# Spreading the input loads of a hybrid decoder block over the units that need them

## The chip, the cores and the metric

The kernel runs on the 8 cores of one Trainium2 chip. Each core computes one of the 8 sequences of the batch, with its own copies of the weights and without any exchange between cores. The metric is the device time in microseconds (us) of the slowest core.

## The reference

One layer of a decoder block on 2048 tokens of width 1024, with 16 learned meta tokens in front (dropped from the output). Cut to what matters:

```
def mixer(xn, w_in, ...):
    h = xn @ w_in                                  # 1024 -> 2560
    b_gate, c_gate, h_a, glu_val, glu_gate = split(h)        # 512 columns each
    y_a = b_gate * causal_conv(c_gate * h_a, conv_a_w)       # 3 taps
    g   = glu_val * sigmoid(glu_gate)
    z   = causal_conv(g, conv_b_w) + conv_b_bias             # 31 taps
    y_b = silu(layer_norm(z, gain, bias))
    return concat(y_a, y_b) @ w_out

h = concat(meta, x)
h = h + rms_norm(mixer(rms_norm(h)))
f = (silu(n @ w_gate) * (n @ w_up)) @ w_down, with n = rms_norm(h)      # 1024 -> 2816 -> 1024
out = (h + rms_norm(f))[16:]
```

## The kernel before

The engines run programs of their own, in an order written out by hand, and meet at semaphores. Three stages follow each other:

1. The gated group with the 31-tap convolution. x comes in 16 tiles of 128 tokens (512 KB each). ScalarE sums the squares of a tile (`x_sq`, L571) and makes the reciprocal root (`x_rs`, L577 and L580), VectorE scales it (`x_norm`, L746), TensorE transposes it (`x_tr`, L343) and VectorE copies it to `xnT` (L756). The first four tiles are done before anything else, the others between the units. Then there are 16 *units* m: channel group cc = m % 4, token group tg = m // 4 of 512 tokens. A unit is two projections of 8 matmuls each from `xnT` with weight chunks `wb[2*cc]` (value) and `wb[2*cc+1]` (gate) (L336, tile `w_out`, where these chunks lie for the time being), a sigmoid on ScalarE (L594) and a product on VectorE (`glu`, L773) into `gt`. Units 0 to 3 do 16 meta columns as well. SyncE (SP) writes the product to a scratch in HBM (`write_g`, L300) and one unit later reads it back in four shifted pieces (`read_g`, L311, the *gather*), of which TensorE makes the convolution `conv(m - 3)` after the projections of unit m (32 matmuls, L388).
2. The 3-tap group and the layer norm, from 12 weight chunks that pass through a ring of 6 buffers (`wring`, tile `wr`, L213); then the output projection (L503).
3. The FFN, gate and up (L336 again, tile `xn2T`), then down (L541).

The loads are issued by two engines. POOL's queue: chunks 0 and 1 of `wb` at once (`load_bchunk`, L217), chunks 2 to 7 when the third tile of x has landed, then, when all of x has landed, the first six chunks of stage 2 one behind the other (`load_chunk`, L213); from the seventh on each waits for a buffer of the ring. SP's queue: the first gain, the meta tokens, tiles 0 to 3 of x, two small tables; when the second tile has landed, tiles 4 to 11 (from tile 8 on a buffer must have been given back by `x_norm`); then the writes and gathers unit by unit, and tiles 12 to 15 in unit 3. A wait on one of these engines holds everything queued behind it there.

`s_bv` and `s_bg` count value and gate projections, `s_glu` and `s_sig` the products and sigmoids. A projection waits until its PSUM bank is free: bank n % 2 for values (the product two groups ago), 2 + n % 2 for gates (the sigmoid two groups ago), where n = `group(m)` counts the meta groups too. `X_AT = {1: 1, 2: 4, 3: 8}` says at which units the tiles of a later token group are worked in: the squares in units X_AT and X_AT + 1, where one `x_rs` for four tiles follows (two table loads of ScalarE), the scaling in X_AT + 1, the transposes behind that.

Of the kernel before, what the change touches and what calls it, by code (L numbers as in the profile page):

```python
# [17 lines left out]
NMETA = 16  # L18
# [7 lines left out]
NWR = 6  # L26
NXS = 8
# [8 lines left out]
def build_nc():  # L36
# [106 lines left out]
    d_x = [sem("d_x%d" % s) for s in range(NXS)]  # L143
# [11 lines left out]
    s_bv, s_bg, s_bz = sem("s_bv"), sem("s_bg"), sem("s_bz")  # L155
# [30 lines left out]
    C_A, C_F = 0, 12  # L186
# [3 lines left out]
    def group(m):  # L190
        return 2 * m + 1 if m < 4 else m + 4
# [16 lines left out]
    def pool_prog(pool):  # L208
        def load_chunk(n):
            if n >= NWR:  # L210
                _, last_group, count = chunks[n - NWR]
                pool.wait_ge(last_group, count)
            pool.dma_start(out=wring[n % NWR][:, :, :].rearrange("p k e -> p (k e)"),  # L213
                           in_=chunks[n][0]).then_inc(d_w[n % NWR], 16)

        def load_bchunk(j):
            pool.dma_start(out=w_out[:, j, :], in_=w_in_d[12 + j // 2 + 4 * (j % 2)]).then_inc(d_wb[j], 16)  # L217

        pool.memset(ones_row, 1.0).then_inc(s_row, 1)
        load_bchunk(0)  # L220
        load_bchunk(1)
        pool.memset(ident_b[:, :], 1.0).then_inc(s_ident, 1)
        pool.wait_ge(s_ident, 1)
        pool.affine_select(out=ident_b[:, :], in_=ident_b[:, :], pattern=[[-1, 128]], compare_op=ALU.is_equal,
                           fill=0.0, base=0, channel_multiplier=1).then_inc(s_ident, 1)
        pool.memset(ones_src, 1.0 / WA).then_inc(s_ones, 1)
        for i in range(NRG):
            pool.memset(gt[i][:, 0:30], 0.0).then_inc(s_zero, 1)

        pool.wait_ge(d_x[2], 16)  # L230
        for j in range(2, 8):
            load_bchunk(j)


        pool.memset(mask[:, :], 0.0).then_inc(s_mask, 1)
        for s4 in range(4):
            pool.wait_ge(s_mask, s4 + 1)
            pool.affine_select(out=mask[:, :], in_=mask[:, :], pattern=[[-1, 32]], compare_op=ALU.not_equal, fill=1.0,
                               base=-32 * s4, channel_multiplier=1).then_inc(s_mask, 1)
        pool.wait_ge(s_mask, 5)  # L240
        pool.wait_ge(d_cw, 16)
        for cc in range(4):
            pool.tensor_tensor(out=w4[:, 4 * cc:4 * cc + 4, :, :].rearrange("p q m c -> p (q m) c"),
                               in0=mask[:, :].unsqueeze(1).broadcast_to([128, 32, 32]),
                               in1=cw[:, 32 * cc:32 * cc + 32].unsqueeze(2).broadcast_to([128, 32, 32]),
                               op=ALU.mult).then_inc(s_w4, 1)

        pool.wait_ge(d_x[NXS - 1], 32)
        for n in range(C_F + NWR):
            load_chunk(n)  # L250
            if n in (6, 8, 10, 11):

                hh = (6, 8, 10, 11).index(n)
                pool.wait_ge(s_bv, 20)
                pool.wait_ge(s_bg, 20)
                pool.dma_start(out=w_out[:, hh * 2:(hh + 1) * 2, :].rearrange("p k e -> p (k e)"),
                               in_=w_out_d[:, hh * 2 * D:(hh + 1) * 2 * D]).then_inc(d_wo, 16)
        f = 0
        for i in range(NT):

            pool.wait_ge(s_post, 2 * i + 2)
            pool.dma_start(out=h[:, i, :], in_=x_d[i * 128:(i + 1) * 128, :], accum_op=ALU.add).then_inc(d_h[i], 16)
            if i == 0:

                pool.wait_ge(s_yb, 16)
                pool.wait_ge(s_ya, 16)
            while f < (i + 1) // 2:
                pool.dma_start(out=w_down[:, f:f + 1, :], in_=w_down_v[:, f:f + 1, :]).then_inc(d_wd, 16)
                f += 1
        for n in range(C_F + NWR, len(chunks)):  # L270
            load_chunk(n)
            if n % 2 == 1 and f < NF:
                pool.dma_start(out=w_down[:, f:f + 1, :], in_=w_down_v[:, f:f + 1, :]).then_inc(d_wd, 16)
                f += 1


    def sp_prog(sp):
        def load_x(i):
            if i >= NXS:
                sp.wait_ge(s_xn, i - NXS + 2)  # L280
            sp.dma_start(out=ystage[:, i % NXS, :], in_=x_d[i * 128:(i + 1) * 128, :]).then_inc(d_x[i % NXS], 16)

        sp.dma_start(out=grow, in_=gains_d[0:1, :]).then_inc(d_ga, 16)
        sp.dma_start(out=meta_sb, in_=meta_d).then_inc(d_meta, 16)
        for i in range(4):
            load_x(i)
        sp.dma_start(out=cw[:, :], in_=cw_d).then_inc(d_cw, 16)
        sp.dma_start(out=parT[:, :, :].rearrange("p c k -> p (c k)"), in_=par_d).then_inc(d_par, 16)
        sp.wait_ge(d_x[1], 16)
        for i in range(4, 12):  # L290
            load_x(i)


        def write_g(m):
            cc, tg = m % 4, m // 4
            sp.wait_ge(s_glu, group(m) + 1)
            if m < NRG:
                sp.wait_ge(s_zero, NRG)
            c0 = 0 if tg == 0 else GOFF
            sp.dma_start(out=gd[cc, :, c0 + 512 * tg:GOFF + 512 * (tg + 1)],  # L300
                         in_=gt[m % NRG][:, c0:GOFF + 512]).then_inc(d_gw[m % NRG], 16)


        def read_g(m):
            cc, tg = m % 4, m // 4
            sp.wait_ge(d_gw[m % NRG], 16 * (m // NRG + 1))
            if m >= NRG:
                sp.wait_ge(s_bz, m - NRG + 1)
            for s4 in range(4):
                u0 = 15 + tg * 512 + s4  # L310
                sp.dma_start(out=g4[m % NRG][32 * s4:32 * s4 + 32, :, :],  # L311
                             in_=gd[cc, :, u0:u0 + G4W].rearrange("(q c) u -> c q u", q=4)).then_inc(d_g4[m % NRG], 16)

        for m in range(NU):
            write_g(m)
            if m >= 1:
                read_g(m - 1)
            if m == 3:
                for i in range(12, NT):
                    load_x(i)  # L320
        read_g(NU - 1)
        sp.wait_ge(s_xn, NT + 1)
        sp.dma_start(out=gain_a[:, :], in_=gains_d[2:3, :].partition_broadcast(128)).then_inc(d_ga, 16)
        sp.dma_start(out=gain_b[:, :], in_=gains_d[1:2, :].partition_broadcast(128)).then_inc(d_gb, 16)
        sp.wait_ge(s_post, 2 * NT)
        sp.dma_start(out=gain_b[:, :], in_=gains_d[3:4, :].partition_broadcast(128)).then_inc(d_gb, 16)
        for i in range(NT):
            sp.wait_ge(s_res, i + 1)
            sp.dma_start(out=out_d[i * 128:(i + 1) * 128, :], in_=h[:, i, :]).then_inc(d_out, 16)
        sp.wait_ge(d_out, 16 * NT)  # L330


    def pe_prog(pe):
        def proj(bank, w, src, col0, ncol, done):
            for k in range(KD):
                mm = pe.matmul(bank[:, 0:ncol], w[:, k, :], src[:, k, col0:col0 + ncol],  # L336
                               start=(k == 0), stop=(k == KD - 1))
            mm.then_inc(done, 1)
# [26 lines left out]
            x_tr(n)  # L365


        def glu(n, cc, col0, ncol):
            if n >= 2:
                pe.wait_ge(s_glu, n - 1)  # L370
            else:
                pe.wait_ge(s_gain, 2)
            proj(banks[n % 2], wb[2 * cc], xnT, col0, ncol, s_bv)
            if n >= 2:
                pe.wait_ge(s_sig, n - 1)
            proj(banks[2 + n % 2], wb[2 * cc + 1], xnT, col0, ncol, s_bg)
# [15 lines left out]
        for m in range(NU):  # L392
            cc, tg = m % 4, m // 4
            if cc == 0:
                pe.wait_ge(s_xT, 4 * tg + 5)
            if tg == 0:
                pe.wait_ge(d_wb[2 * cc], 16)
                pe.wait_ge(d_wb[2 * cc + 1], 16)
                glu(2 * cc, cc, 0, NMETA)
            glu(group(m), cc, NMETA + tg * 512, 512)  # L400
            for t in range(1, NG):
                if m == X_AT[t] + 2:
                    x_tr(4 * t + 1)
                    x_tr(4 * t + 2)
                if m == X_AT[t] + 3 and t >= 2:
                    x_tr(4 * t + 3)
                    x_tr(4 * t + 4)
            if m >= AHEAD:
                conv(m - AHEAD)
            if m == X_AT[1] + 2:  # L410
                x_tr(7)
                x_tr(8)
# [33 lines left out]
        for cc in range(4):  # L446
# [8 lines left out]
            for tg in range(NG):  # L455
                if tg + 1 < NG:
                    ch(cc, tg + 2)
                m = 4 * cc + tg
# [519 lines left out]
```

## Time and profile before

| | |
|---|---|
| median of 3 runs | 791.35 us (789.44 to 905.67) |
| the profiled execution's own time | 792.66 us |
| its span, slowest core (core 1) | 791.0 us |
| spans of the other cores | 781.8 to 790.5 us |
| TensorE (PE) busy | 732.1 us, 93% |
| VectorE (DVE), ScalarE (ACT), GpSimd (POOL) busy | 273.0, 234.6, 95.8 us |
| chain that ended last | PE 84%, DMA 6%, DVE 4%, ACT 2% |

The span is from a core's first to its last instruction; the device time has 1.66 us more. PE is busy in almost all of the span and heads the chain that ended last. The DMA part of that chain is in the first stage.

### The profile page before, as it was taken

Reading aid. Unit: us, or ns where it says so; the run is one execution under the profiler, and the core shown is the slowest. Engines: PE = TensorE matmul, PEld = TensorE weight load, DVE = VectorE, ACT = ScalarE, POOL = GpSimd, SP = SyncE. Lnnn points to the kernel's source line nnn. Section 1 sums busy time; section 2 is a strip of 40 time slices with the busy share of each in tenths; the row PEclk is TensorE's granted clock in tenths of the full one; section 3 lists DMA queues with packets and bytes.
Section 4 is the critical chain, followed back from the end, with each engine's and each line's share of the span. In section 5 each row is a group of like instructions: output and inputs, shape, how many; then the busy total and the mean of one; then the engine's idle time right before and its main releaser. Section 6 shows DMA issues by size and latency. Waiting matters only on the chain.

```text
span 791.0 us, 11297 instructions; the slowest of 8 cores (781.8 to 791.0 us)
## 1 busy us (share of the span) xinstructions
PE 732.1 (93%) x3972; PEld 333.9 (42%) x3972; DVE 273.0 (35%) x451; ACT 234.6 (30%) x483; POOL 95.8 (12%) x171
## 2 busy tenths in 40 slices
PE   3787799998999898999999999998999999999996
PEld 1343344443443443444444444443444444444442
DVE  4236162245544784122112224444121221112222
ACT  4534533354235563211111132221211111112111
POOL 3401000011001323122221110000111111100000
PEclk9899899999999998999999999999999999999998
DMA  8968556255102999777775540111354444400111
GB/s 226 220 146 180 136 120 137 71 94 89 32 15 41 183 156 167 134 122 115 110 113 89 73 74 28 54 54 59 75 79 72 77 71 76 81 1 28 65 68 53
DMA packets 38535, 74.78 MB, mean 95 GB/s; under 512 B 4417, under 2 KB 14785, under 8 KB 38482
## 3 DMA queue, kind: packets, MB, share of 16 engines
q0 software_dynamic: 21600, 44.57, 35.1%
q1 hardware_dynamic: 16882, 29.50, 13.1%
q8 instruction: 33, 0.54, 0.3%
q14 instruction: 20, 0.16, 0.1%
HBM read 99.70 MB, written 10.53 MB: 139 GB/s over the span
## 4 chain that ended last, share of the span: by engine, by line
PE 84%; DMA 6%; DVE 4%; ACT 2%; issue 2%; SPq 1%; POOL 0%; DVEq 0%; ACTq 0%; POOLq 0%
PE bank L336 54%; PE bank L541 19%; PE bank L503 5%; PE bank L388 3%; DMA sb_w_out<-w_in 2%; DMA sb_g4mem<-gd 2%; DMA sb_y<-x 1%; PE bank L472 1%; PE bank L343 1%; DVE sb_h L889 1%; DVE sb_xn L728 1%; ACT sb_tmpB L674 0%; ACT sb_h L685 0%; SPq L311 0%; DVE sb_t_tok L889 0%
## 5 line engine op out<-in xcount | busy, mean ns | idle before, releaser
L336 PE MATMUL bank<-sb_xn2T,sb_wr 128*128 128x512 bf16 x1408 | 310.0, 384 | 6.4 <-DVE sb_h L889 3.3
L336 PEld LDWEIGHTS bank<-sb_xn2T,sb_wr 128*128 128x128 bf16 x1408 | 139.0, 99 | 177.1 <-issue 14.8
L541 PE MATMUL bank<-sb_w_down,sb_actb 128*128 128x512 bf16 x704 | 153.4, 379 | 1.9 <-DVE sb_actb L920 1.9
L920 DVE TENSOR_TENSOR sb_actb<-bank,sb_sring 128x512 bf16<-128x512 f32 x88 | 60.9, 692 | 249.7 <-PE bank L336 249.7
L712 ACT ACTIVATE sb_sring<-bank 128x512 f32<-128x512 f32 x88 | 52.5, 597 | 245.6 <-PE bank L336 245.6
L541 PEld LDWEIGHTS bank<-sb_w_down,sb_actb 128*128 128x128 bf16 x704 | 68.4, 98 | 83.8 <-issue 2.8
L336 PE MATMUL bank<-sb_xnT,sb_wr 128*128 128x512 bf16 (+1 forms) x448 | 87.9, 349 | 7.9 <-DVE sb_y L870 6.6
L336 PE MATMUL bank<-sb_xnT,sb_w_out 128*128 128x512 bf16 (+1 forms) x320 | 63.9, 353 | 8.6 <-DMA sb_w_out<-w_in 3.9
L336 PEld LDWEIGHTS bank<-sb_xnT,sb_wr 128*128 128x128 bf16 x448 | 38.3, 97 | 55.7 <-issue 13.4
L213 POOL DMA_DIRECT2D sb_wr<-w_gate x44 | 23.2, 528 | 296.2 <-PE bank L336 296.2
L503 PE MATMUL bank<-sb_w_out,sb_y 128*128 128x512 bf16 x256 | 56.9, 379 | 0.1
L685 ACT ACTIVATE sb_t_tok<-bank 128x512 f32<-128x512 f32 x32 | 19.1, 597 | 104.6 <-PE bank L541 86.9
L336 PEld LDWEIGHTS bank<-sb_xnT,sb_w_out 128*128 128x128 bf16 x320 | 26.8, 101 | 44.7 <-issue 20.4
L388 PE MATMUL bank<-sb_g4mem,sb_w 128*32 128x512 bf16 x512 | 32.0, 394 | 10.1 <-DMA sb_g4mem<-gd 9.5
L503 PEld LDWEIGHTS bank<-sb_w_out,sb_y 128*128 128x128 bf16 x256 | 24.6, 98 | 28.7 <-issue 0.6
L213 POOL DMA_DIRECT2D sb_wr<-w_up x44 | 23.2, 528 | 74.7 <-PE bank L336 74.7
L773 DVE TENSOR_TENSOR sb_gt<-bank,sb_tmpA 128x512 bf16<-128x512 f32 (+1 forms) x20 | 11.7, 587 | 49.5 <-ACT sb_tmpA L594 49.5
L883 DVE TENSOR_TENSOR sb_stats<-sb_stats 128x1 f32<-128x1 f32 x32 | 5.0, 156 | 60.7 <-ACT sb_t_tok L685 50.9
L213 POOL DMA_DIRECT2D sb_wr<-w_in x12 | 6.4, 550 | 156.2 <-PE bank L336 118.6
L902 DVE COPY sb_xn2T<-bank 128x1024 bf16<-128x1024 bf16 x16 | 11.0, 688 | 37.9 <-PE bank L343 37.9
L388 PEld LDWEIGHTS bank<-sb_g4mem,sb_w 128*32 128x32 bf16 x512 | 12.9, 99 | 26.1 <-issue 16.0
L685 ACT ACTIVATE sb_h<-bank 128x512 f32<-128x512 f32 x32 | 18.9, 592 | 16.6 <-PE bank L503 16.5
(87 smaller groups left out, 466.7 us busy)
## 6 DMA issues: line engine op xcount, KB each, us to landing
sb_wr<-w_gate POOLq DMA_DIRECT2D x44, 256.0 KB, 3.5
sb_wr<-w_up POOLq DMA_DIRECT2D x44, 256.0 KB, 4.7
sb_g4mem<-gd SPq DMA_DIRECT2D x64, 135.0 KB, 3.6
sb_y<-x SPq DMA_DIRECT2D x16, 512.0 KB, 10.5
sb_h<-x POOLq DMA_DIRECT2D x16, 512.0 KB, 6.9
out<-sb_h SPq DMA_DIRECT2D x16, 512.0 KB, 2.6
sb_w_down<-w_down POOLq DMA_DIRECT2D x22, 256.0 KB, 5.6
sb_wr<-w_in POOLq DMA_DIRECT2D x12, 256.0 KB, 6.0
```

The costliest lines, as they stand in the source:

```text
L213: pool.dma_start(out=wring[n % NWR][:, :, :].rearrange("p k e -> p (k e)"), in_=chunks[n][0]).then_inc(d_w[n % NWR], 16)
L336: mm = pe.matmul(bank[:, 0:ncol], w[:, k, :], src[:, k, col0:col0 + ncol], start=(k == 0), stop=(k == KD - 1))
L343: mm = pe.transpose(tp[:, k, 0:np_], src[0:np_, k * 128:(k + 1) * 128], ident_b[0:np_, 0:np_])
L388: mm = pe.matmul(banks[6 + m % 2][32 * q:32 * q + 32, :], w4[:, 4 * cc + q, k, :], g4[m % NRG][:, q, 4 * k:4 * k + 512], start=(k == 0), s ...
L472: mm = pe.matmul(banks[5][:, :], diag3[cc % 2][:, k, :], ca_bf[m % 2][:, k:k + 512], start=(k == 0), stop=(k == 2))
L503: mm = pe.matmul(banks[2 * (i % 3) + dh][:, :], y[:, k, i * 128:(i + 1) * 128], w_out[:, k, dh * 512:(dh + 1) * 512], start=(k == 0), stop ...
L541: mm = pe.matmul(banks[2 * (j % 3) + dh][:, :], actb[:, f, j * 128:(j + 1) * 128], w_down[:, f, dh * 512:(dh + 1) * 512], start=(f == 0), ...
L685: act.activation(out=dst[:, dh * 512:(dh + 1) * 512], in_=banks[bank0 + dh][:, :], func=AF.Square, accum_out=scol(SH + 2 * i + dh)).then_i ...
L712: act.activation(out=sring[n % 2][:, :], in_=banks[n % 4][:, :], func=AF.Silu).then_inc(s_silu, 1)
L773: dve.tensor_tensor(out=gt[m % NRG][:, c0:c0 + ncol], in0=banks[n % 2][:, 0:ncol], in1=tmpA[n % 2][:, 0:ncol], op=ALU.mult).then_inc(s_glu, 1)
L902: dve.tensor_copy(xn2T[:, :, j * 128:(j + 1) * 128], tp[:, :, :]).then_inc(s_x2T, 1)
L920: dve.tensor_tensor(out=actb[:, f, t2 * 512:(t2 + 1) * 512], in0=banks[4 + n % 4][:, :], in1=sring[n % 2][:, :], op=ALU.mult).then_inc(s_a ...
```

## The change

Four edits, all in the first stage:

- POOL issues chunk 1 when the second tile of x has landed, no longer at once.
- SP issues tiles 8 to 11 of x in unit 1, behind its write and the gather of unit 0, no longer ahead of unit 0; and tiles 12 to 15 in unit 4, no longer in unit 3.
- POOL issues the first six chunks of stage 2 one each when the gate projections of units 7 to 12 are done, no longer all of them when x has landed.
- PE does both value projections of a unit (16 columns and 512) before the two gate projections in units 0 to 3, and waits for the value chunk and the gate chunk separately. In the other units the order stays.

```
         pool.memset(ones_row, 1.0).then_inc(s_row, 1)
         load_bchunk(0)
-        load_bchunk(1)
...
+        pool.wait_ge(d_x[1], 16)
+        load_bchunk(1)
         pool.wait_ge(d_x[2], 16)
         for j in range(2, 8):
             load_bchunk(j)
...
-        pool.wait_ge(d_x[NXS - 1], 32)
         for n in range(C_F + NWR):
+            if n < NWR:
+                pool.wait_ge(s_bg, group(7 + n) + 1)
             load_chunk(n)
...
         sp.wait_ge(d_x[1], 16)
-        for i in range(4, 12):
+        for i in range(4, 8):
             load_x(i)
...
             write_g(m)
             if m >= 1:
                 read_g(m - 1)
-            if m == 3:
+            if m == 1:
+                for i in range(8, 12):
+                    load_x(i)
+            if m == 4:
                 for i in range(12, NT):
                     load_x(i)
...
             if tg == 0:
                 pe.wait_ge(d_wb[2 * cc], 16)
+                glu_v(2 * cc, cc, 0, NMETA)
+            glu_v(group(m), cc, NMETA + tg * 512, 512)
+            if tg == 0:
                 pe.wait_ge(d_wb[2 * cc + 1], 16)
-                glu(2 * cc, cc, 0, NMETA)
-            glu(group(m), cc, NMETA + tg * 512, 512)
+                glu_g(2 * cc, cc, 0, NMETA)
+            glu_g(group(m), cc, NMETA + tg * 512, 512)
```

`glu_v` and `glu_g` are the two halves of the former `glu`, with the waits that each half had.

## Rows read from the trace of the kernel before

**Rows 1.** Spans and clocks of the cores: span, mean granted TensorE clock.
```profile
core 1: 791.0 us, clock 0.980
core 2: 786.4 us, clock 0.984
...
core 7: 790.5 us, clock 0.982
```

**Rows 2.** Chain that ended last, 0 to 160 us, core 1: start, length, what.
```profile
70.45 12.52 DMA sb_g4mem<-gd
```

**Rows 3.** PE's timeline, core 1: start, length, instruction, idle before and its releaser.
```profile
21.91 5.30 PE L336 MATMUL bank<-sb_xnT,sb_w_out 128*128 128x16 bf16 x32 [1.26 <-DVE sb_xnT L756]
...
35.72 7.35 PE L336 MATMUL bank<-sb_xnT,sb_w_out 128*128 128x16 bf16 x48 [3.18 <-DMA sb_w_out<-w_in]
44.43 3.61 PE L336 MATMUL bank<-sb_xnT,sb_w_out 128*128 128x512 bf16 x16 [1.37 <-DVE sb_gt L773]
...
83.32 3.39 PE L388 MATMUL bank<-sb_g4mem,sb_w 128*32 128x512 bf16 x32 [8.74 <-DMA sb_g4mem<-gd]
...
90.20 1.91 PE L388 MATMUL bank<-sb_g4mem,sb_w 128*32 128x512 bf16 x32
```

**Rows 4.** PE's timeline of core 4, units 0 and 3.
```profile
21.36 6.34 PE L336 MATMUL bank<-sb_xnT,sb_w_out 128*128 128x16 bf16 x48 [1.26 <-DVE sb_xnT L756]
...
40.41 4.21 PE L336 MATMUL bank<-sb_xnT,sb_w_out 128*128 128x16 bf16 x32 [2.41 <-DVE sb_gt L773]
```

**Rows 5.** PE's timeline of core 2, units 0 and 3, and conv(4).
```profile
21.51 6.89 PE L336 MATMUL bank<-sb_xnT,sb_w_out 128*128 128x16 bf16 x48 [1.26 <-DVE sb_xnT L756]
...
41.12 4.21 PE L336 MATMUL bank<-sb_xnT,sb_w_out 128*128 128x16 bf16 x32 [2.41 <-DVE sb_gt L773]
...
78.73 3.29 PE L388 MATMUL bank<-sb_g4mem,sb_w 128*32 128x512 bf16 x32 [6.86 <-DMA sb_g4mem<-gd]
```

**Rows 6.** PE's timeline of core 7, conv(4).
```profile
83.67 3.60 PE L388 MATMUL bank<-sb_g4mem,sb_w 128*32 128x512 bf16 x32 [10.16 <-DMA sb_g4mem<-gd]
```

**Rows 7.** All engines' timeline, core 1, the first tiles of x.
```profile
10.97 1.27 DVE L746 SCALAR_TENSOR_TENSOR sb_xn<-sb_y,sb_stats,sb_gain_a 128x1024 bf16<-128x1024 f32 x1
11.77 1.06 ACT L571 ACTIVATE sb_zb<-sb_y 128x1024 bf16<-128x1024 f32 x1 [1.37 <-DMA sb_y<-x]
...
20.76 0.69 DVE L756 COPY sb_xnT<-bank 128x1024 bf16<-128x1024 bf16 x1 [0.77 <-PE bank L343]
```

**Rows 8.** Tile w_out, core 1: issue of chunks 2 to 7, and their landing.
```profile
L217 POOL DMA_DIRECT2D sb_w_out<-w_in x6: 535/560/575, 14.9 to 17.5; - x6
...
DMA to landing us min/median/max: 9.6/17.0/22.7
```

**Rows 9.** Tile wr, core 1: issue of stage 2's first six chunks, and their landing.
```profile
L213 POOL DMA_DIRECT2D sb_wr<-w_in x6: 547/572/598, 66.0 to 68.7; - x6
...
DMA to landing us min/median/max: 5.7/10.3/14.1
```

**Rows 10.** Tile y, core 1: issue of tiles 12 to 15 of x, and their landing.
```profile
L281 SPq DMA_DIRECT2D sb_y<-x x4: 368/379/1206, 52.8 to 54.2; - x4
...
DMA to landing us min/median/max: 7.7/8.8/11.3
```

**Rows 11.** Tile g4mem, core 1: the gather of unit 4, issue and landing.
```profile
L311 SPq DMA_DIRECT2D sb_g4mem<-gd x4: 302/514/1336, 67.8 to 70.5; - x4
...
DMA to landing us min/median/max: 9.5/11.4/12.5
```

**Rows 12.** Tile g4mem, core 1: landing of unit 3's gather, issued 58.8 to 60.4.
```profile
DMA to landing us min/median/max: 6.1/6.6/7.3
```

**Rows 13.** Tile g4mem, core 1: landing of a gather issued 116.4 to 117.7.
```profile
DMA to landing us min/median/max: 2.6/3.5/3.9
```

**Rows 14.** Stretches, core 1: busy time (count) of PE, PEld, DVE, ACT, POOL, granted clock, DMA share, GB/s.
```profile
83.00:91.00 8.00, 7.68 (x64) 3.17 (x68) 0.00 (x0) 4.03 (x7) 0.00 (x0) 0.79 0.52 119
110.00:120.00 10.00, 9.60 (x80) 4.08 (x80) 2.23 (x4) 3.46 (x6) 0.00 (x0) 1.00 0.55 134
```

More of the change, by code:

```diff
@@ L220, in pool_prog @@
         load_bchunk(0)
-        load_bchunk(1)
         pool.memset(ident_b[:, :], 1.0).then_inc(s_ident, 1)
@@ L228, in pool_prog @@
             pool.memset(gt[i][:, 0:30], 0.0).then_inc(s_zero, 1)
+        pool.wait_ge(d_x[1], 16)
+        load_bchunk(1)
         pool.wait_ge(d_x[2], 16)
@@ L246, in pool_prog @@
                                op=ALU.mult).then_inc(s_w4, 1)
-        pool.wait_ge(d_x[NXS - 1], 32)
         for n in range(C_F + NWR):
+            if n < NWR:
+                pool.wait_ge(s_bg, group(7 + n) + 1)
             load_chunk(n)
@@ L289, in sp_prog @@
         sp.wait_ge(d_x[1], 16)
-        for i in range(4, 12):
+        for i in range(4, 8):
             load_x(i)
@@ L317, in sp_prog @@
                 read_g(m - 1)
-            if m == 3:
+            if m == 1:
+                for i in range(8, 12):
+                    load_x(i)
+            if m == 4:
                 for i in range(12, NT):
@@ L365, in pe_prog, with glu_v @@
             x_tr(n)
-        def glu(n, cc, col0, ncol):
+        def glu_v(n, cc, col0, ncol):
             if n >= 2:
@@ L373, in glu, with glu_g @@
             proj(banks[n % 2], wb[2 * cc], xnT, col0, ncol, s_bv)
+        def glu_g(n, cc, col0, ncol):
             if n >= 2:
@@ L397, in pe_prog @@
                 pe.wait_ge(d_wb[2 * cc], 16)
+                glu_v(2 * cc, cc, 0, NMETA)
+            glu_v(group(m), cc, NMETA + tg * 512, 512)
+            if tg == 0:
                 pe.wait_ge(d_wb[2 * cc + 1], 16)
-                glu(2 * cc, cc, 0, NMETA)
-            glu(group(m), cc, NMETA + tg * 512, 512)
+                glu_g(2 * cc, cc, 0, NMETA)
+            glu_g(group(m), cc, NMETA + tg * 512, 512)
             for t in range(1, NG):
```

## The prediction

> **What bounds the kernel now.** I read the spans of the cores first [rows 1]: core 1 ends last with 791.0 us, core 7 is 0.5 behind it, core 2 is at 786.4. No die is apart from the other, so what differs between cores is work or waits of their own. Then the chain that ended last. It runs over PE almost everywhere; the change can only give back what is not PE at full speed, and what is left of that behind 132 us isn't touched by any edit. The largest other piece is one gather of 12.5 us [rows 2]. Then PE's own timeline of core 1 up to 132 us, which shows what each wait is worth on the engine that matters [rows 3]: the first projection starts at 21.9; unit 2 waits 3.2 us for its weight chunks and then runs 7.35 us for work of some 4.2; conv(4) waits 8.7 us for its gather and takes 3.39 us where the next takes 1.9. Behind that PE is idle only for fractions of a us in each unit. The same view for three other cores [rows 4 to 6] shows the gather's wait on them too (6.9 and 10.2 us), but no such chunk wait on core 2.
>
> Why conv(4) waits: the gather of unit 4 is issued from 67.8 to 70.5 and its four pieces land 9.5 to 12.5 us later, the last at 83.0 [rows 11]. A gather with nothing beside it lands in 2.6 to 3.9 us [rows 13]. Beside this one lie six chunk loads, issued 66.0 to 68.7, landing at 71.7 to 82.8 [rows 9]. They all start there because POOL had waited for the last tile of x. That is the third edit's target.
>
> **The change part by part.** All on core 1, in its profiled execution.
>
> *Chunk 1 behind the second tile.* It is 512 KB less in the queues up to 11.7 us. ACT waits 1.37 us for the second tile of x, and the copy of the fourth ends at 21.45, half a us ahead of PE's first projection [rows 7]. Ceiling of the gain: VectorE starts the first scaling at 10.97 and has four scalings of 1.27 and four copies of 0.69, 7.8 us, plus about 0.9 for the last transpose, so it can't end before 19.65: 1.8 us. The floor is nothing, should ACT's wait just move to the third or fourth tile. Two queues share the engines: with one of them short of 0.5 MB in the first 10 us, at the 314 GB/s that tiles 12 to 15 get (three of 524 KB landing in the 5.0 us from 60.5 to 65.5 [rows 10]), the second tile comes about 1.7 us earlier. I take 1.5, near the ceiling, since ACT's idle time at this tile is just what is being removed. Chunk 1 itself, issued near 10.5, needs to be there at 23 for the gate; 8 us suffice even at half rate. The wait holds only chunks 2 to 7 on POOL, which waited for the third tile anyway.
>
> *Tiles 8 to 11 in unit 1.* 2 MB leave the queue that runs beside chunks 2 to 7, which land at 24.5 to 40.2 now (issued 14.9 to 17.5, 9.6 to 22.7 us to land) [rows 8]. While both queues have work a chunk takes some 3.2 to 3.9 us, alone about 2. Tiles 4 to 7 then end about 30, and the chunks land at some 19, 23, 27, 31, 33, 35: each 4 to 5 us earlier. Need: chunk 2 at about 26, chunk 4 at 31, chunk 5 at 33. So the chunk waits of PE go. What is late next? Core 4 shows it: in unit 3 PE waits 2.41 us for VectorE's product, not for DMA [rows 4], since ScalarE has two squares, `x_rs` and two table loads in unit 2. From the first projection to the end of unit 3 core 4 takes 40.41 + 4.21 - 21.36 = 23.3 us, core 2 (no chunk wait) 41.12 + 4.21 - 21.51 = 23.8 [rows 5], core 1 44.43 + 3.61 - 21.91 = 26.1 [rows 3]. Core 1 comes down to 23.5, the others stay. The moved issues themselves: four issues of about 0.4 us on SP in unit 1, ahead of the write of unit 2, which has about 4 us of room. Tiles 8 to 11 land at about 44 and are wanted at 48.
>
> *Values ahead of gates.* Nothing is added, but the 16-column gate projection (0.28 us) used to run while PE would wait for the previous product anyway, and now comes after it: 0.28 us each in units 1 and 3, 0.56 in all; in unit 2 ScalarE covers it. At the other end it lets unit 0 start without chunk 1, which is worth nothing at 21 us if the chunk is there by then. Bounds: 0 to 0.85 us lost. I take 0.5. Units 0 to 3 on core 1: 26.1 to 24.0, a gain of 2.1; core 2 loses 0.5, core 4 0.5.
>
> *The six chunks in units 7 to 12.* The wait of 8.74 us and the low clock behind it (the granted clock is 0.79 over 83 to 91 us [rows 14]; the matmuls run on the 1.2 GHz level there after PE had been idle; 3.39 against 1.84 us of progress per convolution) go: 8.74 + 1.55 = 10.3 us. Are they paid back later? From unit 7 on a unit takes 5.4 us with the DMA engines at 0.55 [rows 14]; a chunk takes about 1.9 us of them (the last five of the six landed within 11.1 us, 2.2 us each, beside a gather [rows 9]), making 0.90. Full, but it fits, and a gather's last piece has 6.8 us from issue to need (the end of the product of unit m + 1 to that of unit m + 3) against 3.9 us now; I allow 2 us more beside a chunk, and that is covered. If the cover failed, each of six units would pay. Nothing waits behind these waits on POOL but the chunks, and stage 2 wants the first at 132 minus the gain, three units behind unit 12.
>
> *Tiles 12 to 15 in unit 4.* This is what replaces the wait. They used to land from 60.5 to 65.5 (issued 52.8 to 54.2, up to 11.3 us before) [rows 10], ahead of the gather of unit 4. Now they are issued behind the gather of unit 3, so about 4.2 us behind the end of unit 4's projections, and the gather of unit 4 is issued 6.8 us later into the same queue. Before, the gather of unit 3 was in that place: issued 6.0 us behind the first tile, it landed 6.1 to 7.3 us after issue, 14.9 us behind that tile's issue, where a free one takes up to 3.9 [rows 12, 13]. The same for the gather of unit 4 gives 4.2 + 14.9 = 19.1 us behind unit 4's projections; conv(4) wants it at 18.0 to 18.5. A wait of 0 to 3 us; I take 0.8, without a fall of the clock.
>
> The row shows a gather landing just with the last tile queued ahead of it [rows 10, 12]. The Trainium skill (DMA: Bandwidth & Descriptors, Queues, rings and completion order) says that descriptors of one ring are taken in order and that an engine goes round between queues; by that rule, this move speaks against the change in unit 4, and the trace agrees within 0.6 us. The same page (Specifications) puts HBM at about 358 GB/s for a core; an estimate by it would drain the four tiles (2.1 MB) in 5.9 us where the row's rate makes it 6.7, and the wait of 0.8 us would be nothing.
>
> *Sum.* Core 1: 1.5 + 2.1 + 10.3 - 0.8 = 13.1, span 777.9. Core 7: 790.5 - 1.5 - (10.16 + 1.7) + 0.8, and about 1 us in its early units: 777. Core 2: 786.4 - 1.5 + 0.5 - (6.86 + 1.4) + 0.8 = 777.9. The cores come together, as their difference was these waits; the slowest is at 778. With the 1.66 us around the span that is 779.7 for an execution like the profiled one, which is 1.3 above the median of the runs: **778.5 us**, 1.6% less.
>
> **The rivals.** (a) *Everything goes, and more.* The low clock in unit 0 (5.30 us for 3.8 of work on core 1 [rows 3], 6.34 on core 4 [rows 4]) goes too, as PE has transposes closer together, and conv(4) waits for nothing: another 1.9 + 0.8 + 0.5, 775.3. Against it: PE has as much idle time ahead of unit 0 as before. (b) *The gather of unit 4 stays late*: its queue holds 2 MB of x, and it is 3.5 us late, with the low clock again for 1.5: 778.5 + 4.2 = 782.7. For it: the row of unit 3's gather; against it: nothing of POOL's queue runs beside. (c) *Not the chunks*: conv(4) waits as long for its gather with only x beside it, and the cure is just the early 3 us: 788. Against it: the landing of 83.0 follows the chunks' 82.8. (d) *Slower than before*: the chunk in each of units 7 to 12 holds the gather beside it as the six did, 9.5 us and more [rows 11]. From 6.8 us on PE waits; 9.5 is 2.7 late, with 1.5 for the clock 4.2 us six times, 25 us: 778.5 + 25 = 804. Against it: one chunk is 2 us of DMA, not 11, and the mean share stays under 1.
>
> **How the numbers follow.** Forecast 0.66; (a) 0.13; (b) 0.15; (c) 0.03; (d) 0.03. The forecast's own bounds: 0 to 1.8 for the first tiles, 0 to 0.85 for the order, 0 to 3 for conv(4), and 1.5 for the slowest of eight cores from run to run: 775.5 to 783. With (a) and (b) the range is 774 to 785. 2%, about what a measurement of this kernel tells from no change, is 775.5 and 807.2. Below 775.5 lie most of (a) and a little of the forecast, 0.16; above 807.2 at most a part of (d), 0.01.
>
> **What would show it.** The second tile's square starts at 10.4 instead of 11.8, and PE's first projection near 20.4. No PE wait names `w_out`'s DMA in units 0 to 3; unit 3 still waits 2.4 us for VectorE. Conv(4) waits under 2 us, and its 32 matmuls take 1.9. Gathers of units 7 to 12 land in 4 to 6 us, with the DMA share near 0.9 and PE without waits there. Stage 2 starts near 119 instead of 132.1. Wrong would be the forecast if the gathers beside single chunks took over 6.8 us, or if the clock fell at a new place.

## The result and the profile after

The changed kernel takes 783.89 us (median of 9 runs, 781.46 to 788.03) where the kernel before takes 791.02 (median of 9): ratio 0.9912, 95% interval 0.9886 to 0.9938. It is faster by 7.1 us, 0.9%. The forecast was 778.5, 1.6%; direction and range (774 to 785) held, the gain is 55% of the one forecast. Some executions, like the one of 905.67 us among those of before, are slow, with a lower clock on the cores of one die; the ratios and mean spans below leave them out.

The profiled execution took 785.04 us, 1.5 more than its slowest span. Spans and clocks of the cores:

```profile
core 0: 774.8 us, clock 0.992
core 1: 776.9 us, clock 0.992
core 2: 774.1 us, clock 0.993
core 3: 783.5 us, clock 0.986
...
core 7: 775.0 us, clock 0.993
```

Against [rows 1], core 1 gained 14.1 us, core 2 12.3 and core 7 15.5, each more than its own sum said (13.1, 8.5, 13.5). For core 1 that excess isn't the edits': its stage 2 starts at 121.2 us instead of 132.1, 10.9 earlier, and the other 3.2 us are gained behind that, where no edit acts and where the eight cores differ by as much among themselves (653.7 to 659.0 us from there to the end before, 654.0 to 658.4 after). PE's waits of over 0.7 us there are the same in both traces; what differs is the clock, by whose lower level PE loses 6.8 us before and 3.2 after in the two stretches shown (an estimate: the share missing to 1.00, times 20 us). Core 1 from 300 to 320 and from 540 to 560 us, columns as in [rows 14], first in the kernel before, then in the changed one:

```profile
300.00:320.00 20.00, 16.74 (x65) 6.79 (x64) 7.89 (x16) 6.61 (x17) 4.58 (x6) 0.83 0.94 173
540.00:560.00 20.00, 16.85 (x72) 7.14 (x70) 7.77 (x13) 3.80 (x9) 0.00 (x0) 0.83 0.14 54
```
```profile
300.00:320.00 20.00, 19.06 (x82) 8.38 (x83) 3.64 (x7) 4.27 (x6) 4.62 (x8) 0.91 0.96 159
540.00:560.00 20.00, 20.00 (x87) 8.79 (x86) 3.46 (x5) 4.87 (x7) 2.37 (x5) 0.93 0.43 79
```

Now core 3 ends last, 3.2 us better than its 786.7 before. The mean of the eight spans went from 786.4 to 776.4, by 10.0 (8.8 of it ahead of stage 2, 1.2 behind), the largest of them only from 791.0 to 783.5.

PE's timeline of core 1 (start, length, instruction, idle before and its releaser), in which L342 is the projection, L396 the convolution and L349 the transpose:

```profile
22.00 6.68 PE L342 MATMUL bank<-sb_xnT,sb_w_out 128*128 128x16 bf16 x40 [1.16 <-DVE sb_xnT L767]
...
41.80 0.35 PE L342 MATMUL bank<-sb_xnT,sb_w_out 128*128 128x16 bf16 x8 [2.21 <-DVE sb_gt L784]
42.39 3.82 PE L342 MATMUL bank<-sb_xnT,sb_w_out 128*128 128x512 bf16 x24 [0.25 <-DVE sb_gt L784]
...
73.89 1.91 PE L396 MATMUL bank<-sb_g4mem,sb_w 128*32 128x512 bf16 x32 [1.10 <-DMA sb_g4mem<-gd]
...
97.80 1.91 PE L396 MATMUL bank<-sb_g4mem,sb_w 128*32 128x512 bf16 x32 [0.45 <-DMA sb_g4mem<-gd]
```

This is what was forecast against [rows 3]: no wait for `w_out`'s DMA in units 0 to 3, the wait of 2.2 us for VectorE in unit 3 that core 4 had before [rows 4], conv(4) 1.1 us late in place of 8.7 and at full clock, 1.91 us. A new small wait stands at conv(8), at 97.8. The same view of core 3:

```profile
20.91 5.39 PE L342 MATMUL bank<-sb_xnT,sb_w_out 128*128 128x16 bf16 x32 [1.16 <-DVE sb_xnT L767]
...
40.20 5.41 PE L342 MATMUL bank<-sb_xnT,sb_w_out 128*128 128x512 bf16 x24 [0.25 <-DVE sb_gt L784]
...
76.21 3.61 PE L396 MATMUL bank<-sb_g4mem,sb_w 128*32 128x512 bf16 x32 [4.03 <-DMA sb_g4mem<-gd]
103.10 1.91 PE L396 MATMUL bank<-sb_g4mem,sb_w 128*32 128x512 bf16 x32 [0.67 <-DMA sb_g4mem<-gd]
```

Here conv(4) still waits 4.0 us and then needs 3.61 us for its 32 matmuls, the low clock, which PE also has in unit 3 (5.41 us where core 1 has 3.82). Why this core: issue and landing of tiles 12 to 15 of x, and of the gather of unit 4, on core 3,

```profile
L283 SPq DMA_DIRECT2D sb_y<-x x4: 375/378/851, 58.3 to 59.7; - x4
...
DMA to landing us min/median/max: 9.7/11.9/14.1
...
L313 SPq DMA_DIRECT2D sb_g4mem<-gd x4: 302/474/662, 65.4 to 67.4; - x4
...
DMA to landing us min/median/max: 5.6/5.9/8.4
```

and the same tiles on core 0, where conv(4) did not wait at all:

```profile
L283 SPq DMA_DIRECT2D sb_y<-x x4: 377/380/684, 56.7 to 58.1; - x4
...
DMA to landing us min/median/max: 5.8/7.2/8.8
```

The same four tiles are down 8.8 us behind their issue on core 0 and 14.1 on core 3; the gather queued behind them ends at 75.8 instead of 69.9. Which core is slowest changes: over the nine executions the slowest was core 3, 6, 4, 7, 1, 5, 3, 0 and 4, each 2.9 to 7.1 us above that execution's mean. Averaged over the executions, no core is more than 1.5 above the mean of 776.9.

So two numbers are given for each run below: the ratio of device times, which the slowest core sets, and the mean of the eight spans over the executions, set against that of the kernel before on the same chip (786.4 to 787.0). The second has a standard deviation between executions of 0.6 to 1.0 us; it is 1.5 to 2.0 for "chunks later" and for the three kernels with the gather first. Three stretches of the profiled execution, as means over the cores, locate a difference, from one execution each: PE's first projection, from there to the end of unit 3, and from there to stage 2's first projection.

| kernel | ratio (95% interval) | mean span against before | first projection | units 0 to 3 | to stage 2 |
|---|---|---|---|---|---|
| before | 1 | | 21.9 | 24.1 | 83.7 |
| changed | 0.9912 (0.9886 to 0.9938) | -9.5 (one execution of before) | 20.7 | 24.4 | 75.8 |
| changed, again | 0.9899 (0.9831 to 0.9967) | -8.6 | 20.7 | 24.1 | 76.1 |
| chunks only | 0.9905 (0.9869 to 0.9941) | -8.1 | 22.3 | 24.0 | 76.9 |
| tiles only | 0.9979 (0.9957 to 1.0001) | -2.1 | 22.3 | 23.6 | 83.1 |
| old order | 0.9890 (0.9859 to 0.9921) | -8.5 | 21.7 | 24.3 | 75.9 |
| chunk 1 early | 0.9923 (0.9902 to 0.9945) | -7.7 | 22.3 | 23.9 | 76.4 |
| a tile per unit | 0.9939 (0.9911 to 0.9967) | -4.6 | 20.9 | 24.3 | 81.2 |
| tiles two and two | 0.9944 (0.9922 to 0.9966) | -6.4 | 21.0 | 24.3 | 79.8 |
| chunks later | 0.9922 (0.9886 to 0.9958) | -7.8 | 21.3 | 24.4 | 79.1 |
| both | 0.9889 (0.9865 to 0.9912) | -9.0 | 20.9 | 24.4 | 77.8 |
| gather first | 1.0027 (0.9994 to 1.0060) | 0.0 | 20.6 | 24.3 | 82.7 |
| gather, then tiles | 1.0048 (1.0013 to 1.0083) | +2.7 | 20.6 | 24.1 | 85.3 |
| gather first, chunks later | 0.9973 (0.9950 to 0.9997) | -4.2 | 20.9 | 24.1 | 78.4 |

### The profile page after: what moved, and what is told of

It is laid out like the page before. It is cut to its first block, busy times and chain, and to the rows that moved or that the text cites. A ratio compares the mean times of both kernels' runs of the same rounds, so it can differ in the third digit from the quotient of the medians.

```text
span 783.5 us, 11303 instructions; the slowest of 8 cores (773.3 to 783.5 us)
## 1 busy us (share of the span) xinstructions
PE 729.7 (93%) x3972; PEld 333.2 (43%) x3972; DVE 272.8 (35%) x451; ACT 235.2 (30%) x483; POOL 96.0 (12%) x171
## 4 chain that ended last, share of the span: by engine, by line
PE 83%; DVE 5%; ACT 4%; DMA 4%; issue 3%; SPq 1%; DVEq 0%; ACTq 0%
PE bank L342 53%; PE bank L552 19%; PE bank L514 5%; PE bank L396 3%; DMA sb_g4mem<-gd 2%; PE bank L483 1%; DMA sb_y<-x 1%; PE bank L349 1%; ACT sb_zb L582 1%; DVE sb_h L900 1%; DVE sb_xn L739 1%; SPq L313 0%; ACT L588 0%; ACT sb_tmpB L685 0%; DVE sb_gt L784 0%
## 5 line engine op out<-in xcount | busy, mean ns | idle before, releaser
L342 PE MATMUL bank<-sb_xn2T,sb_wr 128*128 128x512 bf16 x1408 | 307.5, 382 | 6.4 <-DVE sb_h L900 3.3
L342 PEld LDWEIGHTS bank<-sb_xn2T,sb_wr 128*128 128x128 bf16 x1408 | 138.4, 98 | 175.2 <-issue 11.4
L342 PE MATMUL bank<-sb_xnT,sb_wr 128*128 128x512 bf16 (+1 forms) x448 | 88.0, 349 | 7.9 <-DVE sb_y L881 6.6
L342 PE MATMUL bank<-sb_xnT,sb_w_out 128*128 128x512 bf16 (+1 forms) x320 | 63.9, 353 | 7.8 <-DVE sb_gt L784 5.4
L342 PEld LDWEIGHTS bank<-sb_xnT,sb_wr 128*128 128x128 bf16 x448 | 38.2, 97 | 55.8 <-issue 13.5
L342 PEld LDWEIGHTS bank<-sb_xnT,sb_w_out 128*128 128x128 bf16 x320 | 26.7, 101 | 44.1 <-issue 19.8
L396 PE MATMUL bank<-sb_g4mem,sb_w 128*32 128x512 bf16 x512 | 32.3, 396 | 6.0 <-DMA sb_g4mem<-gd 6.0
L784 DVE TENSOR_TENSOR sb_gt<-bank,sb_tmpA 128x512 bf16<-128x512 f32 (+1 forms) x20 | 11.6, 584 | 44.9 <-ACT sb_tmpA L605 44.9
L839 DVE TENSOR_TENSOR sb_xn<-bank,sb_tmpA 128x512 bf16<-128x512 f32 x16 | 11.1, 692 | 35.5 <-PE bank L342 20.0
```

The costliest lines, as they stand in the source:

```text
L396: mm = pe.matmul(banks[6 + m % 2][32 * q:32 * q + 32, :], w4[:, 4 * cc + q, k, :], g4[m % NRG][:, q, 4 * k:4 * k + 512], start=(k == 0), s ...
L784: dve.tensor_tensor(out=gt[m % NRG][:, c0:c0 + ncol], in0=banks[n % 2][:, 0:ncol], in1=tmpA[n % 2][:, 0:ncol], op=ALU.mult).then_inc(s_glu, 1)
L839: dve.tensor_tensor(out=ca_bf[m % 2][:, 2:514], in0=banks[2 + n % 2][:, :], in1=tmpA[n % 2][:, :], op=ALU.mult).then_inc(s_ca, 1)
```

## The experiments

**One edit alone: the chunks.**

```
-        pool.wait_ge(d_x[NXS - 1], 32)
         for n in range(C_F + NWR):
+            if n < NWR:
+                pool.wait_ge(s_bg, group(7 + n) + 1)
             load_chunk(n)
```

> The kernel before with the third edit alone: the six chunks of stage 2 one each in units 7 to 12; tiles, chunk 1 and the order of projections as before. Theory A (the chunk burst beside the gather of unit 4 is what made conv(4) wait): PE's wait at conv(4) falls from 4.8 to 10.2 us to under 1.5 on all cores, and since tiles 12 to 15 are then issued in unit 3 with nothing else beside them, no core keeps a late gather; mean span of the cores 777 to 779, slowest 781 to 784. Theory B (the tiles of x ahead of the gather in SP's queue did it): the wait stays at 4 us and more on most cores, mean span 783 or more.

Conv(4) waited 0.35 to 1.4 us for its gather on four cores and not at all on the other four; the mean span was 8.1 us below that of before (778.8), and the slowest span 783.6 in the mean of the executions. Theory A holds, theory B is out: this edit alone is nearly the whole gain. In the stretch to stage 2 it is 83.7 to 76.9. What theory A had not said: conv(8) now waits on all eight cores, 0.9 to 2.6 us. The waits for weight chunks in units 1 and 2 are still there, 0.3 to 2.7 us, and one of 2.6 in unit 3 on core 0, but units 0 to 3 are not longer for them (24.0).

**One edit alone: the tiles.** Tiles 8 to 11 in unit 1, 12 to 15 in unit 4, nothing else.

> The kernel before with the second edit alone: tiles 8 to 11 of x in unit 1, 12 to 15 in unit 4; all six chunks still issued at once when the last tile has landed, now about 2 to 4 us later in the units. Theory A: conv(4) or conv(5) waits for its gather as before, 5 to 10 us with the low clock behind it; the waits for the first stage's chunks in units 1 to 3 go (1 to 3 us on three or four cores); mean span 784 to 787. Theory B: the waits at the gathers fall under 2 us, mean span under 780.

Conv(4) is nearly cured, 0 to 1.8 us on all eight cores, but the six chunks go out behind the last tile as before, only later in the units, and now hit the gather of unit 6. PE's timeline and the chunks' landing on core 6:

```profile
75.19 1.91 PE L392 MATMUL bank<-sb_g4mem,sb_w 128*32 128x512 bf16 x32 [0.80 <-DMA sb_g4mem<-gd]
...
89.26 3.60 PE L392 MATMUL bank<-sb_g4mem,sb_w 128*32 128x512 bf16 x32 [8.60 <-DMA sb_g4mem<-gd]
```
```profile
L213 POOL DMA_DIRECT2D sb_wr<-w_in x6: 548/570/596, 73.1 to 75.8; - x6
...
DMA to landing us min/median/max: 6.3/11.4/14.2
```

The wait has moved with the burst, from conv(4) to conv(6), at its old size (2.2 to 8.6 us with the low clock behind it on seven cores, and 3.4 at conv(5) on the eighth). That is the clearest evidence that the burst of six, and not the tiles, made [rows 11]. Mean span -2.1, which is in the range that theory A gave; the place was not conv(4) or conv(5), as it had said, but conv(6).

**The order of projections put back.**

```
             if tg == 0:
                 pe.wait_ge(d_wb[2 * cc], 16)
+                pe.wait_ge(d_wb[2 * cc + 1], 16)
                 glu_v(2 * cc, cc, 0, NMETA)
+                glu_g(2 * cc, cc, 0, NMETA)
             glu_v(group(m), cc, NMETA + tg * 512, 512)
-            if tg == 0:
-                pe.wait_ge(d_wb[2 * cc + 1], 16)
-                glu_g(2 * cc, cc, 0, NMETA)
             glu_g(group(m), cc, NMETA + tg * 512, 512)
```

> The changed kernel with the order of before within units 0 to 3: both 16-column projections, then the value, then the gate projection. From PE's first projection to the end of unit 3 it should take 0.3 to 0.6 us less than the changed kernel (24.4 us mean of the cores) if the gate projection of 16 columns had hidden in a wait; 0 if ScalarE's work in unit 2 covers it; more than it if the order pays. In the time of the slowest core it is lost in the noise: the same within 1.5 us.

None of the three sizes was what counted. Units 0 to 3 took 24.3 against 24.1 to 24.4 us, but PE started 1.1 us later, since it now waited for chunk 1 ahead of everything, 1.3 to 3.0 us on six cores. Core 6, PE's timeline, and the chunk's issue and landing:

```profile
23.11 0.58 PE L342 MATMUL bank<-sb_xnT,sb_w_out 128*128 128x16 bf16 x16 [2.79 <-DMA sb_w_out<-w_in]
```
```profile
L217 POOL DMA_DIRECT2D sb_w_out<-w_in x1: 568/568/568, 12.8 to 12.8; - x1
...
DMA to landing us min/median/max: 10.1/10.1/10.1
```

So the order edit is what makes the delay of chunk 1 affordable: the two value projections run while it lands. In the total it did not show: -8.5 against -8.6.

**Chunk 1 at once again.**

```
         load_bchunk(0)
+        load_bchunk(1)
...
-        pool.wait_ge(d_x[1], 16)
-        load_bchunk(1)
         pool.wait_ge(d_x[2], 16)
```

> The changed kernel with chunk 1 issued at once again; everything else as changed. Theory: the later chunk 1 is worth 1.2 us at PE's first projection (mean of the cores 20.7 us in the changed kernel, 21.9 before), as the first tiles of x share the queues with 0.5 MB less; so the first projection moves back to 21.7 to 22.2, and the mean span of the cores goes from 776.9 to 778. Rival: the first projection stays near 20.7, because the gain came from the other transfers; mean span unchanged.

The first projection went back to 22.3, so the later chunk 1 is worth 1.6 us there; the mean span was 779.4 (-7.7), 1 us worse than the changed kernel, as far as the spread lets one say.

**The 2 MB ahead of the gather of unit 4.** If these make single cores late, one tile per unit should help.

```
-            if m == 4:
-                for i in range(12, NT):
-                    load_x(i)
+            if 4 <= m < 8:
+                load_x(8 + m)
```

> The changed kernel with tiles 12 to 15 of x issued one each in units 4 to 7 and not all four in unit 4. Theory A (the 2 MB of x in SP's queue ahead of the gather of unit 4 are what makes single cores late, and the slowest of eight sets the time): the waits at conv(4), 0.4 to 4.0 us in the changed kernel, go to under 0.5 on all cores; mean span about 1 us less (775.5), the slowest core 779 to 780, ratio to the kernel before 0.984 to 0.987. Theory C (single cores are late by what other cores take of the memory, whatever is queued): mean span the same, the slowest still 782 to 784.

Slower by 4 us in the mean than the changed kernel. Conv(4) did wait less (not at all on six cores, 0.7 and 1.1 us on the other two), but tile 15, issued in unit 7 among gathers and chunks, took 11.6 us. Core 1, issue and landing, and ScalarE and PE waiting for it:

```profile
L283 SPq DMA_DIRECT2D sb_y<-x x1: 437/437/437, 77.6 to 77.6; - x1
...
DMA to landing us min/median/max: 11.6/11.6/11.6
```
```profile
89.39 1.06 ACT L581 ACTIVATE sb_zb<-sb_y 128x1024 bf16<-128x1024 f32 x1 [5.96 <-DMA sb_y<-x]
...
94.12 0.61 PE L348 MATMUL bank<-sb_ident_b,sb_xn 128*128 128x128 bf16 x8 [2.77 <-DVE sb_xn L756]
```

**Two and two,** tiles 12 and 13 in unit 4, 14 and 15 in unit 5:

> The changed kernel with tiles 12 and 13 in unit 4, 14 and 15 in unit 5. Theory A (the 2 MB burst ahead of the gather of unit 4 makes single cores late): waits at conv(4) under 0.5 us and no core with 3 us and more; conv(5) up to 1 us; tile 15 lands by 82, ahead of its squares at about 87, so that the loss of one tile per unit (tile 15 at 89) is not repeated; mean span 776, slowest 780. Theory D (the queue's total load counts, not its order): the wait moves to conv(5) at the same size, mean 777.

The wait at conv(4) was 0.5 to 0.9 us on four cores, 1.6 to 2.6 on three and absent on one, and conv(5) waited 0.4 to 3.4 on all eight. Mean span -6.4, 2 us worse than the changed kernel. That is theory D's picture, the load went on to the next gather. Theory A's remedy fell; its mechanism is not refuted.

**Less beside the gathers of units 7 to 9.**

```
             if n < NWR:
-                pool.wait_ge(s_bg, group(7 + n) + 1)
+                if n < 3:
+                    pool.wait_ge(s_bg, group(10 + n) + 1)
+                else:
+                    pool.wait_ge(s_bc, 4)
```

> The changed kernel with the first three chunks of stage 2 in units 10 to 12 and the next three when stage 2's fourth projection of the first kind is done. Theory D (what is left of DMA waits in units 7 to 10, 0.4 to 1.5 us at conv(4) and as much at 95 to 98 us, is the queues' full load of gathers, tiles and chunks there): these waits go to under 0.5 us, mean span 775 to 776, slowest core 780. Theory C (noise of single cores): nothing changes, mean 777, slowest 782. A wait for the chunks in stage 2 would be a new cost, 0 to 2 us.

No gain: -7.8, with 2.0 of spread between executions, and waits of 0.7 to 3.3 at conv(4) and 0.8 to 3.0 at conv(8). The edit did not do what it was meant to at conv(8): the first of the chunks, issued at 92.6 in unit 10 on core 4, came down just beside that gather, issued from 92.4 to 95.1, as the fourth chunk does in the changed kernel (90.7 on core 1, below). That conv(4) waits on every core, though the first chunk, issued at 72.4 on core 1 of the changed kernel, is no longer near it, says that this wait isn't the chunks'.

**Both moves:**

> The changed kernel with both moves: tiles 12 and 13 in unit 4, 14 and 15 in unit 5; three chunks of stage 2 in units 10 to 12 and three inside stage 2. If the total load of the queues between units 4 and 9 is what is left (theory D), this is the fastest: mean span 774.5 to 775.5, slowest 779, ratio to the kernel before 0.983. If single cores are late for reasons of their own (theory C): as the changed kernel.

Mean span 778.0 (-9.0), ratio 0.9889: not to be told from the changed kernel (-8.6, 0.9899 in a later run, 0.9912 at first). It is the best ratio of all, but no proof of a better version.

**The gathers' place in SP's queue.** On core 1 in both traces the write of unit 5 is issued 9 us behind that of unit 4 (67.29 and 58.34 before, 65.50 and 56.55 after), since ScalarE has squares, `x_rs` and two table loads ahead of unit 5's sigmoid; the gather of unit 4 stands behind this write, and likewise unit 8's behind unit 9's. On core 1 of the changed kernel the gather of unit 8 and the chunk beside it:

```profile
L313 SPq DMA_DIRECT2D sb_g4mem<-gd x4: 313/430/448, 90.6 to 91.9; - x4
...
DMA to landing us min/median/max: 3.6/5.2/5.5
```
```profile
L213 POOL DMA_DIRECT2D sb_wr<-w_in x1: 527/527/527, 90.7 to 90.7; - x1
...
DMA to landing us min/median/max: 5.3/5.3/5.3
```

The last piece is issued at 91.9 and lands at 97.4, and PE wanted it at 97.80 - 0.45 = 97.35. To take the gather out of the write's shadow:

```
-            write_g(m)
             if m >= 1:
                 read_g(m - 1)
+            write_g(m)
```

> The changed kernel with one order changed on SP: in each unit the gather of the unit before is issued ahead of the wait for this unit's product and its write. Theory E (conv(4) and conv(8) wait because their gathers stand behind the writes of units 5 and 9, whose products come 9 us after the one before, ScalarE being held by squares, reciprocal roots and two table loads): gathers 4 and 8 are issued 3 to 5 us earlier; the wait at conv(8), near 98 us, goes to under 0.4 on all cores; conv(4) keeps what the 2 MB of x ahead of it cost, 0 to 1.5; mean span of the cores 1 to 2 us under the changed kernel, slowest 2 us under. Theory D (queues full): the transfers land no earlier, the waits stay, difference 0.

Theory E's remedy fell outright: the whole gain was gone (0.0; ratio 1.0027). What SP waited for, from 30 to 135 us on core 1 (in total, times, longest), in the changed kernel and in this one:

```profile
SPq L298 <- DVE sb_gt L784: 62.1, 15, 15.3
SPq L308 <- DMA gd<-sb_gt: 4.2, 2, 2.5
```
```profile
SPq L308 <- DMA gd<-sb_gt: 55.1, 16, 7.0
SPq L298 <- DVE sb_gt L784: 2.4, 1, 2.4
```

With the gather first, SP stands at L308 until the former write is down, issues the gather for 1.7 us, and only then the next write, though the product has long been there. Write, landing and gather now form a ring, and SP's timeline shows its period:

```profile
76.48 1.72 SPq L313 DMA_DIRECT2D sb_g4mem<-gd  x4
78.30 0.37 SPq L302 DMA_DIRECT2D gd<-sb_gt  x1
83.48 1.72 SPq L313 DMA_DIRECT2D sb_g4mem<-gd  x4
85.30 0.37 SPq L302 DMA_DIRECT2D gd<-sb_gt  x1
```

7.0 us a unit, where PE's unit takes 5.4. Waits of 0.3 to 2.9 us at many convolutions follow on all cores, and single ones of 3.4 to 6.1. With the order of before, the wait for the product hid the landing.

**The same, and tiles 12 to 15 behind the gather of unit 4:**

> As the kernel with the gather first, and tiles 12 to 15 of x behind the gather of unit 4 (in unit 5) instead of ahead of it. Theory A and E together: conv(4) no longer waits on any core; the tiles land at about 72 to 76, ahead of their squares at 77 to 84, but now stand ahead of the gather of unit 5, which has 2 us more room; mean span 1 us under the kernel with the gather first, if conv(5) does not wait in its place. Theory D: conv(5) waits as long as conv(4) did.

Mean span +2.7. Conv(4) has no DMA wait on seven cores, as theories A and E said, and conv(5) or conv(6) waits 1.6 to 8.5 us in its place, as D said.

**The gather first, and the chunks later:**

> As the kernel with the gather first, and the first six chunks of stage 2 later: three in units 10 to 12, three within stage 2. Theory E: with the gathers early a single chunk per unit costs nothing, so the same mean span as with the gather first, within 0.7 us. Theory D: 1 us and more faster, as the queues of units 7 to 9 hold less.

-4.2, 4 us faster than the gather first with a chunk per unit, as theory D said. A reading that fits, but that no further run tests: where the ring of write and gather bounds the units, each landing slowed by a chunk counts.

**The changed kernel again,** on the same chip as the three kernels with the gather first:

> The changed kernel again, word for word, as the partner on the same chip for the three kernels beside it: mean span of the cores 776.5 to 778.5 with the kernel before at 787, slowest 782 to 784. Both theories expect the same.

-8.6, and 782.6 for the slowest in the mean of the executions: as before.

## Why the prediction was right or wrong

*The third edit, 10.3 us on core 1:* right in kind, in place and nearly in size. Core 1's conv(4) went from 8.74 us of wait and 3.39 of work to 1.10 and 1.91, 9.1 us in all; forecast with the 0.8 taken off, 9.5. Alone, the edit gives 8.1 of the mean gain of 8.6 to 9.5. So the other three edits together are worth 0.5 to 1.4 us of the mean, hardly more than the spread, where the sum had 1.5 + 2.1 - 0.8 = 2.8 for them on core 1. Rival (c) is dead by the first two experiments: with the chunks alone moved conv(4) waited at most 1.4 us, and with the tiles alone moved the long wait stayed with the burst. Rival (d) is dead as well: in the changed kernel the gathers of units 7 to 12 landed in 2.6 to 6.2 us on all cores, not 9.5, and the DMA share was 0.82 from 81 to 110 us on core 1, where 0.90 had been worked out.

*Its room of 6.8 us* was wrong where it matters. It is the distance in units that follow each other evenly. For the gathers of units 4 and 8, whose issue stands behind a late write, the room is 72.79 - 67.7 = 5.1 us and 97.35 - 91.9 = 5.5. I had read the late write of unit 5 in the gather's issue time at 67.8 and not asked what set it. So one chunk beside it is already a wait, 0.5 us here, and the 0.9 to 2.6 us at conv(8) with the chunks alone.

*Chunk 1, 1.5 us:* mean of the cores 21.9 to 20.7 in the profiled executions and 1.6 by the experiment. But on core 1, for which the 1.5 had been entered, PE started at 22.0, 0.1 later than before: its first tile was late, and the square of it began at 11.20 us, where before it had begun at 8.68. The 8 us that chunk 1 was given were too few: issued at 13.0, not 10.5, on core 1, it took 9.7.

*The order of projections:* the cost of 0.5 us is not shown cleanly. Units 0 to 3 take 23.6 us with the tiles alone and 23.9 with chunk 1 early, which has the new order; but the old order put back gave 24.3 against 24.1 to 24.4. That it is "worth nothing at 21 us" was wrong: it covers 1.1 us of waiting for chunk 1. The two edits belong together.

*Tiles 8 to 11:* the chunk waits in units 1 to 3 went, as said, and unit 3's wait for VectorE stayed at 2.2. Core 1's units 0 to 3 came down from 26.1 to 24.2 (forecast 24.0). But in the mean of the cores they did not: 24.1 before, 24.1 to 24.4 after. The gain was one of the core that had waited longest for its chunks.

*Tiles 12 to 15, 0.8 us:* 1.1 on core 1, 0 to 1.3 on seven cores, and 4.0 with 1.7 for the clock on the eighth. Rival (b) is what happened, on one core of eight.

*The sum.* For core 1 it was 13.1, and all of it was to come ahead of stage 2, from 132.1 to 119 us. What came is 10.9, to 121.2: -0.1 for chunk 1, 1.9 for units 0 to 3, and 9.1 at conv(4). The span of core 1 fell by more than the sum only because of the 3.2 us in the later stages.

The step that failed is "The cores come together, as their difference was these waits". It forecast that the slowest would be within 1 us of core 1 and core 2. The slowest stood 4.6 us above the mean before, and stands 5.2 above it now (782.1 against 776.9 over nine executions); in the 23 executions of before beside the last runs it was 4.5. So the mean fell by 9.5 us and the slowest by 9 against the profiled execution of before, and the medians of the device time by 7.1. Nor was core 1's difference made of these waits alone: of its 4.6 us above the mean, 2.4 were there when stage 2 began (132.1 against 129.7), and 2.2 came behind, where no edit acts. I had let core 1's own 13.1 go into the time, as if core 1 were slow by its program. Another core takes its place in most executions, in the kernel before as in the changed one.

Core 3 shows where the distance comes from in the changed kernel: 5.6 of its 7.1 us behind the mean are there when stage 2 begins (126.5 against 120.9), and most of that is the wait at conv(4), 4.0 us, with the low clock behind it. Why four tiles land 8.8 us behind their issue on one core and 14.1 on another, from the same program, stays open; no run here isolates one core.

## What to carry to other kernels

Read the gain off the mean of the cores, or off each core for itself, and put it on the median of the runs; the waits of the core that happened to be slowest are partly luck, and the next execution hands them to another. Check each core's gain stage by stage: what is gained where no edit acts is not the change's. A burst of transfers that nobody needs soon is paid by whatever small transfer on the critical path is issued beside it; spread it by need, and compute a transfer's room from the actual issue and need in the trace, unit by unit. Before moving an issue ahead of another one in the same queue, write down what each waits for: a wait that hides another's landing must stay in front of it.

## What the runs showed of the hardware

The time from issue to landing of the same four 512 KB tiles differs by a factor of 1.6 between two cores in one execution (8.8 and 14.1 us for the last), with the same program. In the kernel before it was 8.0 to 11.6 us over the eight cores. PE's clock fell on core 3 in unit 3 after a wait of 2.2 us that core 1 had as well without it: the granted clock was 0.67 from 40.2 to 45.4 us on core 3, a mean of the two levels, and 1.00 in the same work on core 1, and 24 matmuls took 5.41 against 3.82 us. Equal idle time doesn't mean an equal clock.
